# Borders between the stages of a two-layer decoder step: last products freed block by block, splits made during them, weights parts and row statistics moved

### What is the reference?

```python
def sgu_mixer(h, w_in, ln_g, ln_b, w_s, b_s, w_out):
    z = gelu(h @ w_in);  u, v = split(z, 2);  v = layer_norm(v, ln_g, ln_b)
    mixed = einsum('gts,bnsgc->bntgc', where(causal, w_s, 0), chunks(v)) + b_s
    return (u * mixed) @ w_out, v

def conv_ffn(h, past, norm_g, w_up, conv_w, conv_b, w_down):
    a = rms_norm(h, norm_g) @ w_up
    c = conv_b + sum(conv_w[j] * a_ext[:, j:j + length] for j in range(3))
    gate, val = split(c, 2)
    return (silu(gate) * val) @ w_down

for layer in range(2):
    x = x + mixer(rms_norm(x));  x = x + conv_ffn(x)
```

### Which lines change?

Gate to output product. The last two U tiles leave the loop; tile 15 goes by `rows` and signals each block (`u_free`). ScalarE makes the gate's high parts 0 to 3 inside U tile 15's step, VectorE their low parts ahead of the gating of block 15, with the weights part for the second half of output tile 0 behind it. The input is added first in output tile 0, not between its halves.

Mixer to feed-forward net, in both layers. The second half of output tile 7, or `wo_tile(7)`, goes by `rows` and signals seven blocks (`h_free`). ScalarE and VectorE split features 0 to 6 as these come free; x's last tile, feature 7 and the weights part follow. The sums of squares go to banks 6 and 7 and 64 unused columns of bank 2. TensorE no longer waits for the roots before the second up product.

Last down products. ScalarE converts the first weights buffer before it makes the activation's high part, and issues the state's transfers ahead of both; VectorE makes that buffer's low part in the loop at m = 4. The convolution tap of m = 4 moves to m = 3.

Feed-forward net to QKV. TensorE waits for each area where it is first written. ScalarE squares after all splits; VectorE adds the squares (`add_squares`), POOL no longer does. The row sums stand after the third token tile of the second half. VectorE's weights part moves from m = 6 to m = 5.

```diff
         def attention_pe(pe, token_major):
-            for a in (0, 1):
-                pe.wait_ge(free[a], (A_WO, B_WO)[a])
-            token_major(P_QKV, None, first=16)
-            pe.wait_ge(x_ss, 32)
-            for t in range(TT):
-                ins = pe.matmul(ps[:, 6, t:t + 1], ssum[:, TOK0[t]:TOK0[t] + 128], ones[:, 0:1], start=True, stop=True)
-            ins.then_inc(stat, 1)
+            def row_sums():
+                pe.wait_ge(x_ss, 32)
+                for t in range(TT):
+                    ins = pe.matmul(ps[:, 6, t:t + 1], ssum[:, TOK0[t]:TOK0[t] + 128], ones[:, 0:1], start=True, stop=True)
+                ins.then_inc(stat, 1)
+
+            token_major(P_QKV, None, first=16, between={2: row_sums})
...
+                elif m == 7:
+                    for k in range(KT):
+                        ins = rows(pe, area, 1, k, 128 * k, x_mov, k == 0, k == 7)
+                        if k < 7:
+                            ins.then_inc(h_free, 1)
...
             sum_squares(0)
             zero_halos(0)
-            sum_squares(1)
             attention_pool(pool)
...
+                if n == 15:
+                    for c in range(4):
+                        gate_hi(c)
                 act.wait_ge(w_used, at(2 * P_U + n + 1, 2, i))
...
+            def gate_hi(c):
+                if c < 7:
+                    act.wait_ge(u_free, c + 1)
+                else:
                     act.wait_ge(w_used, 2 * P_OUT)
                 act.wait_ge(gated, c + 1)
                 act.activation(gh[:, c, :], gt[:, c, :], ACT.Copy).then_inc(g_hi, 1)
...
             def ffn(L):
                 P, J = P_F[L], FT * L
+                for k in range(KT - 1):
+                    if L == 0:
+                        act.wait_ge(w_used, 2 * P - 1)
+                    else:
+                        act.wait_ge(h_free, 7 + k + 1)
+                    split_hi(k, 16 + 8 * L)
                 act.wait_ge(w_used, 2 * P)
...
+                if L == 0:
+                    for dst, src in zip(cut(x[:, 7, :]), chunks(1)):
+                        ins = act.activation(dst, src, ACT.Copy)
+                    ins.then_inc(free[1], 1)
+                act.wait_ge(free[1], B_F[L])
+                split_hi(7, 16 + 8 * L)
+                hi(act, 1, P)
+                squares(2 * L, 7)
                 act.wait_ge(stat, STATS[2 * L])
-                for dst, src in zip(cut(rbc), chunks(1)):
+                for dst, src in ((rbc[:, 0:512], ps[:, 6, :]), (rbc[:, 512:1024], ps[:, 7, :]), (rbc[:, 1024:T], ps[:, 2, 320:384])):
                     ins = act.activation(dst, src, ACT.Sqrt, scale=1.0 / D, bias=eps[:, :])
...
+                state(c)
+                hi(act, 0, last - 1)
                 act_hi(1, c, dst=fhx[:, 0, :])
-                hi(act, 0, last - 1)
                 hi(act, 1, last - 1)
-                state(c)
                 if L == 0:
                     for m in range(8):
                         act.wait_ge(free[m % 2], (A_F, B_F)[m % 2][0] + 62 + m // 2 + 1)
                         split_hi(m, 8)
                         if m == 4:
                             hi(act, 0, last)
+                    hi(act, 1, last)
+                    for m in range(8):
                         squares(1, m)
-                    hi(act, 1, last)
...
             v_lo(15)
+            for c in range(4):
+                gate_lo(c)
+            gating(15)
+            lo(dve, 1, P_OUT)
+            for c in range(4, 16):
+                gate_lo(c)
...
+            def add_squares():
+                for m in range(8):
+                    for h in range(2):
+                        c = 16 + 2 * m + h
+                        half = ssum[:, h * (T // 2):(h + 1) * (T // 2)]
+                        dve.wait_ge(x_sq, c + 1)
+                        if m == 0:
+                            dve.wait_ge(stat, STATS[0])
+                            dve.tensor_copy(half, square_slot(1, h)).then_inc(x_ss, 1)
+                        else:
+                            dve.wait_ge(x_ss, c - 1)
+                            dve.tensor_tensor(half, half, square_slot(1, h), add).then_inc(x_ss, 1)
...
-                for k in range(KT):
+                for k in range(KT - 1):
+                    if L == 0:
+                        dve.wait_ge(h_free, k + 1)
                     split_lo(1 if L == 0 else 4, 16 + 8 * L, k)
...
-                    if m in (2, 4):
-                        conv_tap(1, c, 1, (4 - m) // 2)
+                    if m in (2, 3):
+                        conv_tap(1, c, 1, 3 - m)
+                    if m == 4:
+                        lo(dve, 0, last - 1)
...
-                lo(dve, 0, last - 1)
                 lo(dve, 1, last - 1)
...
-                    if L == 0 and m == 6:
+                    if L == 0 and m == 5:
                         lo(dve, 0, last)
                 if L == 0:
                     split_lo(2, 8, 7)
                     lo(dve, 1, last)
+                    add_squares()
...
+                        if first is not None and s == 0 and k == 0 and t in (0, 6):
+                            pe.wait_ge(free[t // 6], (A_WO, B_WO)[t // 6])
...
+                if n == 15:
+                    for k in range(KT):
+                        ins = rows(pe, 0, 1, k, 128 * k, x_mov, k == 0, k == 7)
+                        if k < 7:
+                            ins.then_inc(u_free, 1)
...
+                    if m == 0 and s == 0:
+                        add_x(0, True)
...
+                    elif m == 7 and s == 1:
+                        for k in range(8):
+                            ins = rows(pe, area, s, 8 + k, 128 * k, g_mov, False, k == 7)
+                            if k < 7:
+                                ins.then_inc(h_free, 1)
...
                 up(0, 0, FA, P, first=True)
                 pe.wait_ge(x_ss, 16 * (L + 1 + (L == 1)))
-                pe.wait_ge(free[1], FB)
                 pe.wait_ge(ones_ok, 1)
-                for c, (c0, cn) in enumerate(CH):
-                    ins = pe.matmul(ps[:, 3 + c, 0:cn], ones[:, :], ssum[:, c0:c0 + cn], start=True, stop=True)
+                for o, c0, cn in ((ps[:, 6, :], 0, 512), (ps[:, 7, :], 512, 512), (ps[:, 2, 320:384], 1024, 64)):
+                    ins = pe.matmul(o, ones[:, :], ssum[:, c0:c0 + cn], start=True, stop=True, skip_group_check=True)
                 ins.then_inc(stat, 1)
-                pe.wait_ge(rb_sq, L + 1)
                 up(1, 1, FB, P)
```

More of the change, by code:

```diff
@@ L1931, in _ @@
             pe.wait_ge(tm_free, 40)
-            with pe.Fori(0, 8) as i:
-                for s in range(2):
[L1934 to L1944, removed]
-                        gi = bass.ds(i, 1)
-                        src = wt if t < 8 else ws
-                        bank, col = 3 + t // 2, (t % 2) * 256
-                        pe.matmul(ps[:, bank, col:col + 2 * n], vnh[:, t, :],
-                                  src[:, gi, :, :].rearrange("p o a n -> p (o a n)"), start=t % 2 == 0, stop=False,
-                                  skip_group_check=True)
-                        ins = pe.matmul(ps[:, bank, col:col + n], vnl[:, t, :],
-                                        src[:, gi, 0, :].rearrange("p o n -> p (o n)"), start=False, stop=True,
-                                        skip_group_check=True)
-                    ins.then_inc(mixed, 1)
@@ new lines, in mix @@
+            def mix(n, g, i=None):
+                pe.wait_ge(vn_lo, at(n + 1, 2, i))
+                pe.wait_ge(free[1], at(B_U + n, 2, i))
+                for t in range(TT):
+                    tn = 128 if t < 8 else 64
+                    src = wt if t < 8 else ws
+                    bank, col = 3 + t // 2, (t % 2) * 256
+                    pe.matmul(ps[:, bank, col:col + 2 * tn], vnh[:, t, :],
+                              src[:, g, :, :].rearrange("p o a n -> p (o a n)"), start=t % 2 == 0, stop=False,
+                              skip_group_check=True)
+                    ins = pe.matmul(ps[:, bank, col:col + tn], vnl[:, t, :],
+                                    src[:, g, 0, :].rearrange("p o n -> p (o n)"), start=False, stop=True,
+                                    skip_group_check=True)
+                ins.then_inc(mixed, 1)
@@ new lines, in u_tile @@
+            def u_tile(n, i=None):
+                pe.wait_ge(free[0], at(A_U + n, 2, i))
+                pe.wait_ge(w_lo, at(2 * P_U + n + 1, 2, i))
+                if n == 15:
[3 more added lines that the diff above has]
+                            ins.then_inc(u_free, 1)
+                else:
+                    ins = whole(pe, 0, n % 2, [(128 * k, k, x_mov) for k in range(KT)], True, True)
+                ins.then_inc(w_used, 1)
@@ new lines, in _, with add_x @@
+            with pe.Fori(0, 7) as i:
+                for s in range(2):
+                    u_tile(s, i)
+                    mix(s, bass.ds(i, 1), i)
+            for n in (14, 15):
+                u_tile(n)
```

(17 more changed lines are left out.)

52 lines of the change are left out of this document (23 added, 29 removed).

### Where does the old version spend its time?

How to read it: one execution, slowest core, us unless ns; L and a number is a source line. 1 busy time by engine, 2 the same in 40 slices (tenths; PEclk the granted TensorE clock), 3 DMA queues, 4 the chain that set the end, 5 groups by cost and what they waited for, 6 DMA issues and landing times.

```text
span 2678.3 us, 41849 instructions
## 1 busy us (share of the span) xinstructions
PE 2613.4 (98%) x16831; PEld 2562.5 (96%) x16831; DVE 1512.2 (56%) x2269; ACT 721.7 (27%) x1125; POOL 136.9 (5%) x129
## 2 busy tenths in 40 slices
PE   8999998999999999999999899999999999999998
PEld 8999998999999999999999898579999999999998
DVE  5225888300566566555557576842655555666646
ACT  5212223211322222222223335742322221222221
POOL 0000000001000000000001201522000000000000
PEclk9999999999999999999999899999999999999999
DMA  4111111122111111111111111011111111111112
GB/s 141 40 56 39 52 51 53 49 64 64 33 49 40 48 48 40 48 48 40 48 47 34 44 47 65 19 33 47 38 44 48 48 40 48 47 42 48 42 46 76
DMA packets 192564, 130.94 MB, mean 49 GB/s; under 512 B 6517, under 2 KB 179405, under 8 KB 192461
## 3 DMA queue, kind: packets, MB, share of 16 engines
q1 hardware_dynamic: 181624, 124.15, 15.4%
q10 hardware_dynamic: 10868, 5.79, 0.8%
HBM read 123.73 MB, written 8.15 MB: 49 GB/s over the span
## 4 chain that ended last, share of the span: by engine, by line
PE 94%; DVE 2%; ACT 2%; issue 1%; POOL 1%; DMA 0%; SPq 0%; DVEq 0%; ACTq 0%; POOLq 0%
PE ps L331 74%; PE ps L1915 13%; PE ps L321 1%; PE ps L1855 1%; PE ps L1948 1%; PE ps L921 1%; DVE hl L1641 1%; ACT pr L588 1%; PE ps L1973 1%; PE ps L941 0%; DVE x L1740 0%; ACT hh L1382 0%; DMA wraw<-in_sgu_w_in 0%; PE ps L1951 0%; PE ps L902 0%
## 5 line engine op out<-in xcount | busy, mean ns | idle before, releaser
L331 PE MATMUL ps<-hh,wh 128*128 128x384 f32 (+1 forms) x2640 | 862.1, 327 | 3.8 <-ACT rbc L1400 2.8
L331 PE MATMUL ps<-hh,wl 128*128 128x384 f32 (+1 forms) x2640 | 861.0, 326 | 0.0
L331 PE MATMUL ps<-hl,wh 128*128 128x384 f32 (+1 forms) x2640 | 860.5, 326 | 0.0
L300 ACT ACTIVATE wh<-wraw 128x1024 fp32r<-128x1024 f32 x200 | 212.5, 1063 | 1160.3 <-PE ps L331 1019.3
L331 PEld LDWEIGHTS ps<-hh,wh 128*128 128x128 f32 x2640 | 495.6, 188 | 5.8 <-ACT rbc L1400 3.8
L331 PEld LDWEIGHTS ps<-hl,wh 128*128 128x128 f32 x2640 | 495.6, 188 | 0.0
L331 PEld LDWEIGHTS ps<-hh,wl 128*128 128x128 f32 x2640 | 495.5, 188 | 0.0
L304 DVE TENSOR_TENSOR wl<-wraw,wh 128x1024 fp32r<-128x1024 f32 x200 | 246.7, 1234 | 306.4 <-ACT wh L300 302.8
L1666 DVE TENSOR_TENSOR a_sb<-ps,rbc 128x768 f32<-128x768 f32 x88 | 84.3, 958 | 465.6 <-PE ps L331 464.9
L331 PE MATMUL ps<-fh,wh 128*128 128x384 f32 (+1 forms) x1008 | 330.5, 328 | 5.3 <-DVE wl L304 5.3
L331 PE MATMUL ps<-fh,wl 128*128 128x384 f32 (+1 forms) x1008 | 331.0, 328 | 0.0
(11 more groups left out here) (227 smaller groups left out, 2995.6 us busy)
## 6 DMA issues: line engine op xcount, KB each, us to landing
wraw<-in_ffn_w_up SPq DMA_DIRECT2D x88, 512.0 KB, 3.8
wraw<-in_ffn_w_down SPq DMA_DIRECT2D x44, 512.0 KB, 3.4
wraw<-in_sgu_w_in SPq DMA_DIRECT2D x32, 512.0 KB, 4.3
wraw<-in_sgu_w_out SPq DMA_DIRECT2D x16, 512.0 KB, 3.7
wraw<-in_attn_w_qkv SPq DMA_DIRECT2D x12, 512.0 KB, 3.6
xin<-in_x_prompt SPq DMA_DIRECT2D x8, 512.0 KB, 9.8
xm<-in_x_prompt SPq DMA_DIRECT2D x8, 512.0 KB, 3.7
wraw<-in_attn_w_o SPq DMA_DIRECT2D x32, 128.0 KB, 2.9
```

The source lines that it names most:

```text
L300: act.activation(wh[:, s, :], wraw[:, s, :], ACT.Copy).then_inc(w_hi, 1)
L331: ins = pe.matmul(ps[:, BANK[area] + c, 0:cn], w[:, s, col:col + 128], mov[part][:, k, c0:c0 + cn], start=start and i == 0 and n == 0, sto ...
```

### How fast was the old version?

| | |
|---|---|
| median of 3 runs | 2679.75 us (2679.31 to 2680.57) |
| profiled execution | 2680.05 us |
| its span, first to last instruction | 2678.3 us |
| granted TensorE clock, mean | 0.991 |
| PE busy | 2613.4 us (98%) |
| DVE busy | 1512.2 us (56%) |
| ACT busy | 721.7 us (27%) |
| POOL busy | 136.9 us (5%) |

### What was expected?

TensorE, busy 98% of the span, bounds it; borders cost idle time plus half clock. Gains 8.3 + 6.7 + 6.3 + 4.4 + 19.3 = 45.0 from 2680.05 give 2635.05, less 0.3 for the median: 2634.8 us, range 2629 to 2643.

### What happened to the run time?

The edit saved 1.6% of the run time.

The changed kernel took 2637.6 us (median of 4 runs, 2635.73 to 2638.21), the kernel before 2679.59 us: a ratio of 0.9843, 95% interval 0.9831 to 0.9855, 1.6% faster. Forecast were 2634.8 us and 2629 to 2643. The profiled execution took 2637.08 us, its span is 2635.3 us; for it the sum had said 2635.05 and so missed by 2.0.

What follows compares the result with a forecast made beforehand.

Steps and rivals of the forecast that it cites:

- A: Border from gate to output product: early gate splits and input added first cut 35.5 us to 27.1, gain 8.3.
- waits 0.7: Gate to output product: TensorE arrives for block 4 at 468.0 and waits 0.7 us, its low part ready at 468.7.
- B: Border from mixer to feed-forward: splits follow freed blocks inside output tile 7, 34.2 us to 27.45, gain 6.7.
- E: The mixer to feed-forward border in layer 1: 33.8 us to 27.45, gain 6.3.
- the wait that I put behind the removed one: Before the third up product: root, weights part, reciprocal and first `take` outlast the second up product, 1.4 us idle.
- The third root piece: Mixer to feed-forward: ScalarE's root in three pieces instead of two adds 0.2 us, bounds 0 and 0.66.
- C1: Last down product, layer 0: earlier weights parts remove its 2.67 us wait; gain counted with D.
- D: Border from feed-forward to QKV, C1 counted in: 71.4 us to 52.1, gain 19.3.
- a sum costs 0.7: Feed-forward to QKV: each DVE sum of squares of 544 elements takes 0.7 us, bounds 0.65 and 1.85.
- C2: Last down product, layer 1: the 2.67 us wait and the half clock after it go, gain 4.4.
- Rival 1: The clock falls at the new row sums, price 3.0 us, giving 2638; chance 0.12.
- Rivals 2, 3 and 4: Squares at POOL's pace, 2651, chance 0.10; early splits held back, 2648, 0.10; slower, endless wait for squares, 2685, 0.02.

Runs made afterwards that it cites:

- the test in the old banks: Changed kernel with sums of squares back in area 1 and TensorE waiting for the roots before the second up product, both layers: 2637.68 us.
- the second execution: The changed kernel run once more, unchanged: 2635.58 us.

### Why was the prediction right, point by point?

**A**: 8.4 for 8.3 (the prediction's 35.5 - 27.1 is 8.4 already). The step "waits 0.7" for block 4 was 0.37. **B** and **E**: 6.8 and 6.4 for 6.7 and 6.3. From the end of the sums (681.47 + 2.04 = 683.51) to the end of the first `take` (696.83) it is 13.3 us for 13.35; the wait that I put behind the removed one came as 1.5 for 1.4, and the test in the old banks confirms that nothing else was in it. The third root piece cost 0.15 for 0.2 (1.47 against 1.32). **C1, D**: 19.5 for 19.3. The step "a sum costs 0.7", for which no row existed, was 0.72; the chain of squares ended 17.05 us after the last down tile for 17.2; no wait came, with 0.2 to spare. **C2**: 4.3 for 4.4, but the test shows that the part of it from the clock, 1.75, is a matter of chance, as is 1.5 in C1 (13.74 or 12.20 for the same 72 matmuls).

The mechanism stands: the waits are gone where it said, and each experiment that put one back paid for it, but for the wait for the roots, which cost nothing, as expected. That the borders agree to 0.2 us is partly luck, since two executions of the kernel before differ by up to 1.6 at one border.

**The term that was missing** is the attention stage, which the sum had at zero and the range at 2 us to the fast side only. It cost 2.0 in the profiled execution and 0.1 in the second. Of the four timed runs three have a mean clock of 0.998 and spans of 2635.3 to 2636.3, one has 0.999 and 2633.9, nearly the second execution's 2633.8. The median stood 2.8 above the forecast. It lies inside the range because the range's slow side had room for other events, which didn't come; slower attention was not among them.

**Rival 1**, the clock's fall at the row sums, did not happen in any of the three profiled executions of the changed kernel, though it did in five of its variants, one of them behind a wait of 8.4, four without any wait there. The forecast held here, but a fall at this place was likelier than the 0.12 that I gave it: 4 of the 10 profiled executions with the row sums there and no wait before them show it. Its price is 1.5 (132.64 - 131.14), not the 3.0 that I took from the fall behind idle time. The Trainium skill, "TensorE: Matmul & The Clock Gate" (What's actually happening), has the half rate as the default, which activity lifts; the prediction took from it that a fall behind one-column matmuls is to be expected. The traces show that it is a risk, not a rule: 1092 matmuls behind them took 132.6 with it and 131.1 without. Rivals 2, 3 and 4 are ruled out by the profile: sums at 0.72, splits inside tile 7, no wait at the row sums. POOL's pace without contention, 1.31, would have cost 11.9 us.

### What carries over to other kernels?

Where the bound engine is 98% busy, price each border as idle time plus what the clock takes behind it, and look for what stands second in the queue: the wait behind the removed one (here the `take`, 1.5 us) can be read off the old trace. Where a consumer releases its operand block by block, compare the pace of the next stage's producer with that of the release: here 1.35 against 1.5 us, so the producer kept up. A slower producer was not tried. Before an edit of a few us is judged by medians, find stretches that it alone touches; between kernels that leave it alone such a stretch reproduced to about 0.1 us (A: 408.8 to 408.9 in each variant that leaves it alone) while whole executions of one kernel scattered over 1 to 7. A border with idle time in it is not so steady: in two executions of the kernel before it differed by up to 1.6. So take the old numbers from more than one execution.

### What was unexpected of the hardware?

The granted clock falls in some executions of a program and not in others: 2.67 us of idle time before the last down product brought half clock twice in the first profiled execution of the kernel before, and none in its second, nor in that of the kernel with the wait restored. In the attention stage the falls come in two forms of fixed price: 126.9 or 128.9 us. A VectorE split with both inputs in SBUF takes 2.52 instead of 1.35 us beside POOL's sums, an add from PSUM 1.34 either way.
